# First down projection in seven products of halves, the halo's projections moved, and five changes of order

## The diff under test

The down projection of pass 0 is done in the form that pass 2 uses (two output tiles plainly for both blocks, then 21 half products). The norms `G2H` and `G2A1` are then summed in banks 5 and 6, and summed over the partitions and scaled in the up projection of pass 1, after its tiles 0 and 2. The projections of the halo (keys, values, pool channels) follow the up projection of pass 1, where they stood before it; the masks and the scaling of the two norms move to VectorE's work beside that up projection. Five orders are changed as well: in the last pair of passes 0 and 2, `m3` stands before `m4`; in pass 3 the sums of `GFA0` and `GFA1` follow tiles 0 and 2 in place of 1 and 3; VectorE's scaling of `GFA1` starts five steps later; that of `G2B0` goes in groups of 4, 2 and 2 chunks in place of four pairs; in attention two of the first unit's five gate pieces stand before `scores(2)`.

```diff
-SEVEN_DOWN = (2, 3, 4)
+SEVEN_DOWN = (0, 2, 3, 4)
+WHOLE_FIRST = (0, 2)
...
 def down_steps(p):
-    first = ((6, 0), (6, 1), (7, 0), (7, 1)) if p == 2 else ((6, 0), (7, 0))
+    first = ((6, 0), (6, 1), (7, 0), (7, 1)) if p in WHOLE_FIRST else ((6, 0), (7, 0))
     steps = [("whole", m, s) for m, s in first]
     steps += [("m1", 0), ("m2", 0), ("m1", 1), ("m2", 1)]
...
     steps += [(x, 0) for x in ("m6", "m5", "m7", "m3", "m4")]
-    if p == 2:
+    if p in WHOLE_FIRST:
         steps += [(x, 1) for x in ("m6", "m5", "m7", "m3", "m4")]
-        steps += [(x, 2) for x in ("m1", "m2", "m6", "m5", "m7", "m4", "m3")]
+        steps += [(x, 2) for x in ("m1", "m2", "m6", "m5", "m7", "m3", "m4")]
...
-    SLOT_LIST.extend(("H", x) for x in ("IN2", "INV", "IN0"))
     for w, p, q in (("A", 1, 2), ("B", 3, 4)):
         up(p)
+        if p == 1:
+            SLOT_LIST.extend(("H", x) for x in ("IN2", "INV", "IN0"))
         down(p)
...
-        HH_OFF = 14 * 512
-        hh = areg[:, HH_OFF:HH_OFF + 4096].rearrange("p (c t) -> p c t", c=8)
+        hh = areg[:, XP_OFF:XP_OFF + 4096].rearrange("p (c t) -> p c t", c=8)
...
-        IN_PSUM = ("GFA0", "GFA1", "G2B0", "G2B1", "GFB0")
+        IN_PSUM = ("G2H", "G2A1", "GFA0", "GFA1", "G2B0", "G2B1", "GFB0")
...
 # TensorE, attention
                     scores(i + 1)
+                    if i == 0:
+                        gates(2)
                     scores(i + 2)
-                    gates(5)
+                    gates(5 if i else 3)
                     values(i)
...
 # TensorE (ScalarE alike); halo_in() no longer has sum_rest("G2A1")
             up(0, first_side())
-            down(0, nothing())
+            paired_down(0, nothing())
+            up(1, nothing(), {0: "G2H", 2: "G2A1"})
             halo_in()
-            up(1, nothing())
             down(1, nothing())
...
-            up(3, nothing(), {1: "GFA0", 3: "GFA1"})
+            up(3, nothing(), {0: "GFA0", 2: "GFA1"})
...
 # VectorE
+            def apply_groups(nid, sizes, src, dst):
+
+                chunks = iter(range(8))
+                for n in sizes:
+                    for kc in itertools.islice(chunks, n):
+                        apply(nid, kc, src(kc), dst(kc))
+                    yield
...
+            def later(n, work):
+                for _ in range(n):
+                    yield
+                yield from work
...
-            down(0, masks(), apply_pairs("G2H", lambda kc: xs_ap(kc, 0), lambda kc: hh[:, kc, :]))
-            apply_all("G2A1", *into_hs(1))
-            up(1, nothing())
+            paired_down(0, nothing())
+            up(1, later(1, itertools.chain(apply_pairs("G2H", lambda kc: xs_ap(kc, 0), lambda kc: hh[:, kc, :]),
+                                           apply_pairs("G2A1", *into_hs(1)), masks())))
...
-            up(3, later(3, itertools.chain(apply_pairs("GFA0", *in_place(0)), apply_pairs("GFA1", *in_place(1)))))
-            paired_down(3, later(25, apply_pairs("G2B0", *into_hs(0))))
+            up(3, later(3, itertools.chain(apply_pairs("GFA0", *in_place(0)),
+                                           later(5, apply_pairs("GFA1", *in_place(1))))))
+            paired_down(3, later(25, apply_groups("G2B0", (4, 2, 2), *into_hs(0))))
```

More of the change, by code:

```diff
@@ L220, in down_steps @@
 def down_steps(p):
-    first = ((6, 0), (6, 1), (7, 0), (7, 1)) if p == 2 else ((6, 0), (7, 0))
+    first = ((6, 0), (6, 1), (7, 0), (7, 1)) if p in WHOLE_FIRST else ((6, 0), (7, 0))
     steps = [("whole", m, s) for m, s in first]
     steps += [("m1", 0), ("m2", 0), ("m1", 1), ("m2", 1)]
-    if p != 2:
+    if p not in WHOLE_FIRST:
         steps += [("m1", 2), ("m2", 2)]
     steps += [(x, 0) for x in ("m6", "m5", "m7", "m3", "m4")]
-    if p == 2:
+    if p in WHOLE_FIRST:
         steps += [(x, 1) for x in ("m6", "m5", "m7", "m3", "m4")]
-        steps += [(x, 2) for x in ("m1", "m2", "m6", "m5", "m7", "m4", "m3")]
+        steps += [(x, 2) for x in ("m1", "m2", "m6", "m5", "m7", "m3", "m4")]
     else:
@@ L242, in last_is_m5 @@
 def last_is_m5(p, n):
-    return n == 2 and p != 2
+    return n == 2 and p not in WHOLE_FIRST
 def final_of(p, x):
@@ L362, in ring_places @@
                         if ph != 4 else len(steps))
-                places = UNIT_AT if ph == 2 else (AHEAD_AT[f"DN{n}"],)
+                places = UNIT_AT if ph in WHOLE_FIRST else (AHEAD_AT[f"DN{n}"],)
             else:
                 rank = (base, step_of(ph, ("m4", n // 2)) if n % 2 else step_of(ph, ("m3", n // 2)))
-                places = (UNIT_AT[:4] if ph == 2 else (0,)) if n == 5 else UNIT_AT
+                places = (UNIT_AT[:4] if ph in WHOLE_FIRST else (0,)) if n == 5 else UNIT_AT
             at[k], freed_by[k] = put(places, DFF, rank, ("slot", k))
@@ L371, in ring_places @@
                 rank = (base, max(step_of(ph, ("m5", pair)), step_of(ph, ("m6", pair))))
-                sums_at[x], sums_freed_by[x] = put(UNIT_AT if n < 5 else UNIT_AT[:4] if ph == 2 else (8448,), DFF,
+                sums_at[x], sums_freed_by[x] = put(UNIT_AT if n < 5 else UNIT_AT[:4] if ph in WHOLE_FIRST else (8448,), DFF,
                                                      rank, ("sums", x))
@@ L587, in first_sq @@
             return a_ap(NJ - 16 + kc + (8 if nid == "G1A1" else 0), 1)
-        IN_PSUM = ("GFA0", "GFA1", "G2B0", "G2B1", "GFB0")
+        IN_PSUM = ("G2H", "G2A1", "GFA0", "GFA1", "G2B0", "G2B1", "GFB0")
         def low_ap(nid):
-            if nid in ("G2B0", "G2B1", "GFB0"):
+            if nid in ("G2H", "G2A1", "G2B0", "G2B1", "GFB0"):
                 return Pt[:, 0, half_of(nid) * 512:(half_of(nid) + 1) * 512]
@@ L737, in stream @@
                         block_sums(k - 1)
-                    if kind == "down" and n == (7 if p == 2 else 1):
+                    if kind == "down" and n == (7 if p in WHOLE_FIRST else 1):
                         block_sums(SLOT_NO[p, f"GU{PASS_F[p]}_{NJ // 2 - 1}"])
@@ L1118, in paired_down @@
             def paired_down(p, side):
-                BANK.next = 1 if p == 2 else 3
+                BANK.next = 1 if p in WHOLE_FIRST else 3
                 for x in down_steps(p):
@@ L1187, in halo_in @@
                     ins.then_inc(s_mm, MM.did("k", 0, c))
-                    if c == 0:
-                        sum_rest("G2A1")
                 MM.so_far("slot", k)
@@ L1555, in paired_down @@
                 for x in down_steps(p):
-                    if x == ("m3", 2) and p != 2:
+                    if x == ("m3", 2) and p not in WHOLE_FIRST:
                         scale(NORM_DOWN[p][0])
@@ L1611, in halo_in @@
                     keys_in(0, c)
-                    if c == 0:
-                        scale("G2A1")
                 for tb in range(4):
@@ L1975, in half_diff @@
                         q.wait_ge(s_dve, DV.at("half", p, 1, i))
-                    if n == 2 and p == 2:
+                    if n == 2 and p in WHOLE_FIRST:
                         q.wait_ge(s_mm, MM.at("dn", p, 7, 1))
@@ L2007, in between @@
             def between(p, x):
-                if p == 2:
+                if p in WHOLE_FIRST:
                     if x == ("whole", 6, 0):
-                        half_diff(2, 3, range(6))
+                        half_diff(p, 3, range(6))
                     if x == ("whole", 6, 1):
-                        half_diff(2, 3, range(6, HALF_J))
-                        weight_sum(2, 0, 3)
+                        half_diff(p, 3, range(6, HALF_J))
+                        weight_sum(p, 0, 3)
                     if x == ("whole", 7, 1):
-                        half_diff(2, 2, range(5))
+                        half_diff(p, 2, range(5))
                     if x == ("m1", 0):
-                        half_diff(2, 2, range(5, HALF_J))
+                        half_diff(p, 2, range(5, HALF_J))
                 else:
@@ L2036, in between @@
                     weight_sum(p, 1, 4)
-                if x == (("m3", 1) if p == 2 else ("m5", 1)):
+                if x == (("m3", 1) if p in WHOLE_FIRST else ("m5", 1)):
                     weight_sum(p, 2, 1)
                     weight_sum(p, 2, 2)
-                if x == (("m4", 1) if p == 2 else ("m6", 2)):
+                if x == (("m4", 1) if p in WHOLE_FIRST else ("m6", 2)):
                     weight_sum(p, 2, 3)
-                if x == (("m2", 2) if p == 2 else ("m4", 1)):
+                if x == (("m2", 2) if p in WHOLE_FIRST else ("m4", 1)):
                     weight_sum(p, 2, 4)
```

## What the kernel has to compute

```python
# x: (2, 8192, 1024) float32, D_FF = 2816, chunks of 64 tokens, 8 heads of 64
x = x + 0.5 * swiglu(rmsnorm(x, ffn1_norm), ffn1_w_gate, ffn1_w_up, ffn1_w_down)
h = rmsnorm(x, mix_norm)
u = h @ w_in                        # pool channels | q | k | v, 512 each
y_pool = pool_mixer(u_pool, pool_w, pool_scale) @ w_branch_pool
y_attn = chunk_attention(q, k, v, rel_bias) @ w_branch_attn   # own chunk and 8 before it
gates = sigmoid(h @ w_gate + b_gate)
merged = gates[0] * y_pool + gates[1] * y_attn
x = x + merged @ w_out
x = x + 0.5 * swiglu(rmsnorm(x, ffn2_norm), ffn2_w_gate, ffn2_w_up, ffn2_w_down)
return rmsnorm(x, final_norm)
# swiglu(x, g, u, d) = (silu(x @ g) * (x @ u)) @ d
```

## The kernel as it stood

| | us |
|---|---|
| time, median of 3 runs | 1427.55 (1427.54 to 1429.35) |
| the profiled execution's own time | 1426.54 |
| its span on the slowest core | 1424.8 (cores 1422.2 to 1424.8) |
| TensorE busy | 1391.1 (98%) |
| VectorE busy | 816.5 (57%) |
| ScalarE busy | 567.9 (40%) |
| GpSimd busy | 392.0 (28%) |

### Profiler output for the unedited kernel

How to read it: one execution, slowest core, us unless ns; L and a number is a source line. 1 busy time by engine, 2 the same in 40 slices (tenths; PEclk the granted TensorE clock), 3 DMA queues, 4 the chain that set the end, 5 groups by cost and what they waited for, 6 DMA issues and landing times.

```text
span 1424.8 us, 21308 instructions; the slowest of 8 cores (1422.2 to 1424.8 us)
## 1 busy us (share of the span) xinstructions
PE 1391.1 (98%) x7239; PEld 645.3 (45%) x7357; DVE 816.5 (57%) x1332; ACT 567.9 (40%) x888; POOL 392.0 (28%) x305
## 2 busy tenths in 40 slices
PE   8999999999999999999999999999999999999997
PEld 5444444444444444444444444444444444444444
DVE  4765635112437665555597575596627665555676
ACT  4245312211347733345512444412357634344312
POOL 3177200001000003377500277500000005477300
PEclk9999999999999999999999999999999999999999
DMA  9764556998642134164554488724540164344813
GB/s 202 161 106 84 81 103 108 188 176 149 105 89 55 37 61 87 62 117 89 102 130 70 85 196 202 131 52 75 91 86 2 30 104 74 60 90 85 141 27 118
DMA packets 32039, 142.92 MB, mean 100 GB/s; under 512 B 2880, under 2 KB 5312, under 8 KB 21568
## 3 DMA queue, kind: packets, MB, share of 16 engines
q0 software_dynamic: 19728, 119.28, 47.5%
q1 hardware_dynamic: 12208, 22.28, 4.8%
HBM read 248.25 MB, written 8.39 MB: 180 GB/s over the span
## 4 chain that ended last, share of the span: by engine, by line
PE 85%; DVE 7%; issue 3%; DMA 2%; ACT 1%; POOL 1%; DVEq 0%; another core or an unknown queue 0%; ACTq 0%; POOLq 0%
PE ps L924 26%; PE ps L1023 13%; PE ps L813 12%; PE ps L1037 8%; PE ps L1223 8%; PE ps L1112 6%; PE ps L1286 4%; PE ps L1269 3%; PE ps L1245 2%; DMA xs<-xT 1%; PE ps L820 1%; DVE hs L1729 1%; DVE xs L2049 1%; DMA ring<-wst 1%; PE ps L1168 1%
## 5 line engine op out<-in xcount | busy, mean ns | idle before, releaser
L697 POOL DMA_DIRECT2D ring<-wst x118 | 63.8, 542 | 896.6 <-PE ps L1023 128.6
L924 PE MATMUL ps<-Vt,ring 128*128 128x512 bf16 x853 | 214.4, 379 | 2.6 <-POOL ring L714 0.5
L924 PE MATMUL ps<-hs,ring 128*128 128x512 bf16 x846 | 207.2, 379 | 2.8 <-DVE areg L1935 1.2
L1023 PE MATMUL ps<-hs,ring 128*128 128x512 bf16 x846 | 187.2, 379 | 2.0 <-ACT ftmp L1536 0.8
L1415 ACT ACTIVATE sqt<-xs 128x512 bf16<-128x512 f32 x90 | 56.6, 629 | 241.3 <-DVE xs L2049 109.2
L1037 PE MATMUL ps<-areg,ring 128*128 128x512 bf16 x603 | 132.9, 379 | 0.8
L924 PEld LDWEIGHTS ps<-Vt,ring 128*128 128x128 bf16 x872 | 85.0, 98 | 105.5 <-issue 3.8
L924 PEld LDWEIGHTS ps<-hs,ring 128*128 128x128 bf16 x864 | 84.3, 98 | 104.3 <-issue 3.2
L1023 PEld LDWEIGHTS ps<-hs,ring 128*128 128x128 bf16 x864 | 84.3, 98 | 103.3 <-issue 2.5
L813 PE MATMUL ps<-areg,ring 128*128 128x512 bf16 (+1 forms) x534 | 116.5, 366 | 0.5
L1491 ACT ACTIVATE ftmp<-ps 128x512 f32<-128x512 f32 x130 | 77.4, 597 | 95.5 <-PE ps L924 94.0
(11 more groups left out here) (191 smaller groups left out, 1987.6 us busy)
## 6 DMA issues: line engine op xcount, KB each, us to landing
ring<-wst POOLq DMA_DIRECT2D x80, 1024.0 KB, 10.0
ring<-wst POOLq DMA_DIRECT2D x36, 704.0 KB, 9.5
xs<-xT SPq DMA_DIRECT2D x3, 2048.0 KB, 17.9
outT<-xs SPq DMA_DIRECT2D x12, 512.0 KB, 10.3
areg<-xT SPq DMA_DIRECT2D x3, 1536.0 KB, 16.6
xs<-xT POOLq DMA_DIRECT2D x8, 512.0 KB, 13.4
areg<-wst POOLq DMA_DIRECT2D x4, 704.0 KB, 11.2
outT<-xs SPq DMA_DIRECT2D x8, 256.0 KB, 2.4
```

The source lines that it names most:

```text
L697: e.dma_start(out=slot_ap(k, 0, size), in_=wst[:, o:o + size]).then_inc(s_ring[i], 16)
L924: ins = t.matmul(bank_ap(bank), lhs[:, c * 128:(c + 1) * 128], rhs(c), start=start and c == 0, stop=c == 3, skip_group_check=True)
L1023: ins = t.matmul(bank_ap(b), slot_ap(k, base + kc * 128, base + (kc + 1) * 128), rows[:, kc, cols], start=(kc == 0), stop=(kc == 7))
```

## Expected

TensorE, busy 98% of the span, was taken to bound the kernel. Gains of 4.8 us (down projection) and 3.3 (orders) less 2.1 (square waits) made 6.0 us, so 1421.5 us, between 1418.3 and 1424.3.

## On the chip

Slower: a run takes 0.66% more time than it did.

| | before | changed |
|---|---|---|
| median of the timed runs | 1427.55 us | 1437.3 us |
| ratio to before, 95% interval | | 1.0066 [1.0054, 1.0078] |
| the profiled execution's own time | 1426.54 us | 1435.86 us |
| spans of the cores | 1422.2 to 1424.8 us | 1427.6 to 1433.8 us |
| TensorE busy on the slowest core | 1391.1 us | 1394.7 us |

The changed kernel is slower by 9.4 us (0.0066 of 1427.55; 7.7 to 11.1 by the interval).

A forecast was written before the change was run, and what follows sets the result against it.

The forecast's parts named there:

- the one on the ring: Pass 1 and the halo's three slots: ring starts with two slots, TensorE waits 8 us, about 1430 us; slower given 0.04.
- late weights: Waits for weights in pass 1 and at the halo's slots: no term in the sum, only 8 us in the slower case.
- first down projection in seven products, waits included: Pass 0: 33 fewer matmuls, modelled on pass 2 at 71.2 us against 75.95, 4.8 us gained.
- wait after pass 2: After pass 2: the 0.84 us wait goes, because ScalarE is released a tile earlier.
- waits for the second window's norm: Two waits for `G2B0`'s scaling, 1.27 us together, go with the groups of 4, 2 and 2.
- gate pieces in attention: Before `scores(2)`: two pieces fill about 0.9 of 1.45 us, part returns before `scores(4)`; 0.6 us gained per window, 1.2 in both.
- square behind the high sum, two places: Passes 1 and 3: with `m3` before `m4`, a new wait of about 1.05 us each, 2.1 us lost.
- The wait before the first pair's `m7`: First down projection: pass 2's wait for VectorE's gather, 1.18 us, comes again.
- The five orders: Waits after pass 2, for `G2B0`'s scaling and in attention: 3.3 us gained together, against 2.1 lost to the new square wait.
- The halo's projections: After the up projection of pass 1: they cost the same in their new place.
- The sums and scalings beside pass 1: Moved beside pass 1, they find VectorE and ScalarE idle.

## Review

### Why the prediction was wrong

The prediction was 1421.5 us, faster than the 1427.55 us of before; measured were 1437.3 us. The main cause of the measured time is a clash in the weight ring: the change made the last gate weights of window A (`GB3`) stand in the fixed place of the first output weights (`WO0`), so that the load of `WO0` could only be issued after the last gate product. TensorE stood idle for 8.5 to 11.6 us before the output projection of window A, and ran at half clock behind it, 1.6 us more on the slowest core. Both directions were run: with `GB3` alone moved to another place the changed kernel was 5.4 us faster than before (ratio 0.9962) and not 9.4 us slower, and the kernel before with `GB3` alone moved onto `WO0`'s place became 11.4 us slower, with 11.95 us of idle time at the same point.

The step that failed was the one on the ring: the sum put late weights at nothing. I looked for them in the pass that follows the new down projection and at the halo's three slots, and gave that 8 us and a small chance. There the ring was in time: TensorE waited for no weights in pass 1, in the halo's projections or in attention. What I passed over is that the places of all later slots are worked out anew from the order of slots before them, while a few slots are fixed; a change in pass 0 reaches window A that way, more than 300 us later. By that rule even the order of two products matters: with `m4` before `m3` in the last pair of pass 0 the changed kernel would have had no clash (worked out from the program, not run by itself). The diff names no line of window A for it, but the rule and the fixed place stand side by side in the function it touches.

Point by point, with what was measured on TensorE (lengths of stages are of cores whose clock stayed up):

| step of the prediction | forecast | measured |
|---|---|---|
| first down projection in seven products, waits included | 4.8 us gained | 75.95 to 71.1 us, 4.8 gained on a core whose clock stayed up, as on seven of eight; 3.2 on the one whose clock fell |
| wait after pass 2 | 0.84 gained | 0.84 gained |
| waits for the second window's norm | 1.27 gained | 1.07 less idle time; `w_in` of window B took 56.35 us and not 57.58, so 1.2 gained |
| gate pieces in attention | 0.6 gained in each window | 0.61 less idle time in each, but attention took 64.13 and not 64.43 us in A, and 64.41 and not 64.49 us in B, where a wait of 0.33 us came in later: 0.4 gained in both |
| square behind the high sum, two places | 2.1 lost | 0.87 us of idle time each; the two stretches took 1.00 and 1.03 us less with the order put back, so 2.0 lost |
| late weights | nothing | 11.12 us and 1.6 us at half clock, and 1.24 us of waiting for sums of weights where the kernel before had 0.54 or nothing |

- The down projection. The model taken from pass 2 (72.9 us less the eight matmuls of another norm) was right to 0.1 us of the stage: it went from 162.19 to 233.30 us on core 6, 71.1 us. The wait before the first pair's `m7` came as forecast, but is 1.96 us and not 1.18; 0.43 of the 0.78 us more are two norm matmuls that stood in that place in pass 2. The wait at the last pair, 0.60 us in pass 2, isn't there either. These two roughly cancel, so that the stage comes out to 0.1 us is in part luck.
- The other 0.35 us came in pass 2 as well, and no term of the sum had it. In the three kernels with the new form (the changed one and the two with `GB3` moved) the wait before the first pair's `m7` is 1.53 to 1.57 us there, against 1.18 before and 1.19 with the orders alone, and the down projection of pass 2 takes 73.34 us and not 72.95. VectorE sits idle for 0.38 us before the sum of squares that stands right ahead of the gather, where the profile shows nothing that it waited for; the cause is open.
- What was passed over is the second price of the wait before `m7`. Behind it the clock fell on some cores and not on others, and a core on which it fell needed 1.7 us more for the stage (72.81 against 71.12 us). The time is that of the slowest core, so one such core of eight is enough to take 1.7 of the 4.8 us away. With the clash mended four of eight cores had it. That kernel gained 5.4 us (3.6 to 7.3) where the sum had 6.0; added up from the start of the first down projection on, against a core of the kernel before that doesn't wait for GpSimd, it gained 5.5 us on a core whose clock stayed up and 3.8 us on one whose clock fell.
- The five orders. Run alone they made the kernel 2.1 us faster (0.9 to 3.6; 1.8 us by the lengths of the stages), where the sum had 3.3 less one wait of 1.05, so 2.25. The gate pieces are the term that was too large. The order of `m3` and `m4` works against the other four: with it put back, the kernel with `GB3` moved took 0.9949 of the time of before. The mechanism of that loss is the one forecast. The squares take turns in three tiles, the fourth waits for the high sum, and TensorE then waits for it one instruction later.
- The halo's projections cost 14.6 us in their new place (313.06 to 327.68) and 14.6 before (15.3 less three norm matmuls). The sums and scalings beside pass 1 cost TensorE nothing but the wait of 0.87 us.

The clock behind the long idle time agrees with what the Trainium skill states in "TensorE: Matmul & The Clock Gate", section "What's actually happening": the array has a state of 1.2 GHz for an idle engine and one of 2.4 GHz for a busy one, and activity releases the lower one. The rows here have 0.50 and 1.00 of full speed.

### What to carry to other kernels

Where buffers are placed by a rule that looks at the order of uses, and a few are pinned, print the table of places and "freed by" of both versions before anything else: a slot whose place is freed by the very instruction group before its own use is a full transfer of idle time (11 us here), however far it lies from the edit. A wait of TensorE near 2 us isn't priced by its length alone when the slowest core counts: it can bring the lower clock on some cores. And when tiles rotate, count the users between a tile's release and the reader of its next content: exchanging two products put a square and its reader one instruction apart, 0.87 us of idle time at each of two places, and 1.0 us of time. Idle time and time aren't the same, either: in attention 0.61 us less of idle time brought 0.3 us or less. So take a gain from the length of the stage.

### What the runs showed of the hardware that was not expected

- The same idle time of TensorE, 1.96 to 2.00 us before the same instruction, lowered the granted clock on one core of eight in the changed kernel, on four in the one with `GB3` moved, and on one in the one that has `m4` before `m3` as well. On such a core it was 0.55 of full speed in the 2.7 us behind the wait (core 5 of the changed kernel), and the stage 1.7 us longer. What tells the cores apart wasn't found: on those read in the timeline TensorE had run without a gap for over 30 us before the wait. Behind the wait at the same place in pass 2 the clock stayed at 1.00 on all eight cores: after 1.19 us in the kernel with the orders alone, and after 1.53 to 1.57 us in the three with the new form.
- Five loads of 1024 KB issued together (float32 in the source, bf16 in the ring) moved 153 to 156 GB/s on one core, and the first of them was usable only after 10.17 us. The median of such a load is 10.0 us over the whole kernel before, so it wasn't slower than others; in the kernel before it had been issued 25 us ahead of its use, and its time was hidden.
